# Gate and up products of a SwiGLU layer with a 512-column operand, single banks and the sum of squares one product later

### What is the reference?

```python
def swiglu_ffn(h, w_gate, w_up, w_down):          # FFN_HIDDEN = 2816
    return (jax.nn.silu(h @ w_gate) * (h @ w_up)) @ w_down

for i in range(DEPTH):                             # DEPTH = 4, D_MODEL = 1024, SEQ = 256
    x = x + mixer[i % 3](_rmsnorm(x, attn_norm[i]), ...)
    x = x + swiglu_ffn(_rmsnorm(x, ffn_norm[i]), w_gate[i], w_up[i], w_down[i])
return _rmsnorm(x, final_norm)
```

### Which lines change?

Gate and up products take the form of the down product: high weights times the high and the low x as one operand of 512 columns, then low weights times high x into the second 256 columns. Each output tile then fills a bank by itself, so gate and up have two banks each, and no second pair. VectorE adds the two halves of a bank while it reads it (a reduction over two), and R is multiplied in afterwards: on the gate by VectorE, on silu(gate) for the up factor by GpSimd. The first gate unit takes tiles 0 to 6 of x for both outputs ahead of tile 7. The sums over the partitions come after the first up product instead of after the first gate product, and the split of the fourth unit comes ahead of the guess of rstd. In the latent mixer the shared rotated key is copied to the other 15 heads by one DMA instead of two copies of GpSimd.

```diff
@@ GpSimd
                     pool.wait_ge(f.silu, past + c + 1)
+                    pool.tensor_tensor(tok(buf(2, 512)), tok(buf(2, 512)), both(rstd[:, 0:SEQ]),
+                                       ALU.mult).then_inc(f.scaled, 1)
+                    pool.wait_ge(f.scaled, past + c + 1)
                     pool.wait_ge(f.u_new, past + c + 1)
                     pool.tensor_tensor(buf(3, 512), buf(2, 512), buf(1, 512), ALU.mult).then_inc(f.hid, 1)
...
-                pool.wait_ge(m.krope_new, 1)
-                pool.wait_ge(c.ss, 2)
-                for part, (first, last) in enumerate(((1, HEADS // 2), (HEADS // 2, HEADS))):
-                    pool.tensor_copy(k_all[HD:P, first:last, :],
-                                     k_all[HD:P, 0:1, :].to_broadcast([HD, last - first, SEQ])).then_inc(m.kfill, 1)
-                    pool.wait_ge(m.kfill, part + 1)
@@ ScalarE
+                act.wait_ge(m.krope_new, 1)
+                act.dma_start(k_all[HD:P, 1:HEADS, :],
+                              k_all[HD:P, 0:1, :].to_broadcast([HD, HEADS - 1, SEQ])).then_inc(m.kfill, 16)
...
+                split(b + 3)
                 first_guess(norm, n + 1, 0, SEQ + TOKEN_SUMS[n])
...
-                    split(b + 2 * c + 3)
+                    if c:
+                        split(b + 2 * c + 3)
@@ VectorE
-                model_rstd(n)
+                def sum_halves(dst, b_):
+                    return dve.tensor_reduce(dst, pair(b_).rearrange("p a s -> p s a"), AX_X, ALU.add)
 
                 def gate(c):
-                    dve.wait_ge(unit_used, b + 2 * c + 1)
+                    dve.wait_ge(f.first, 2 * (past + c) + 1)
                     if c:
                         dve.wait_ge(f.silu, past + c)
-                    dve.tensor_tensor(tok(buf(0, 512)), pair(GATE_BANKS[c % 2]), both(R), ALU.mult).then_inc(f.g_new, 1)
+                    sum_halves(buf(0, SEQ), GATE_BANKS[0])
+                    dve.wait_ge(unit_used, b + 2 * c + 1)
+                    sum_halves(buf(1, SEQ), GATE_BANKS[1]).then_inc(f.g_free, 1)
+                    if c == 0:
+                        split(b + 3)
+                        model_rstd(n)
+                    dve.wait_ge(f.g_free, past + c + 1)
+                    dve.tensor_tensor(tok(buf(0, 512)), tok(buf(0, 512)), both(R), ALU.mult).then_inc(f.g_new, 1)
 
                 def up(c):
-                    dve.wait_ge(unit_used, b + 2 * c + 2)
+                    dve.wait_ge(f.first, 2 * (past + c) + 2)
                     if c:
                         dve.wait_ge(f.hid, past + c)
-                    dve.tensor_tensor(tok(buf(1, 512)), pair(UP_BANKS[c % 2]), both(R), ALU.mult).then_inc(f.u_new, 1)
+                    sum_halves(buf(2, SEQ), UP_BANKS[0])
+                    dve.wait_ge(unit_used, b + 2 * c + 2)
+                    sum_halves(buf(3, SEQ), UP_BANKS[1]).then_inc(f.u_new, 1)
...
-                    split(b + 2 * c + 3)
+                    if c:
+                        split(b + 2 * c + 3)
@@ TensorE
-                    pe.wait_ge(m.kfill, h // 8 + 1)
+                    pe.wait_ge(m.kfill, 16)
...
+                def tile(u, b_, a, ks):
+                    for k in ks:
+                        last = halves_product(b_, w_tile(u % 3, a * KT + k), x_tile(k), k == 0, k == KT - 1)
+                    return last
+
+                def whole_tiles(u, banks, first):
+                    pe.wait_ge(lo_done, u + 1)
+                    if first:
+                        for a in range(2):
+                            for k in range(KT - 1):
+                                if a == 0:
+                                    pe.wait_ge(norm.lo, 8 * n + k + 1)
+                                halves_product(banks[a], w_tile(u % 3, a * KT + k), x_tile(k), k == 0, False)
+                        pe.wait_ge(norm.lo, 8 * n + KT)
+                    for a in range(2):
+                        tile(u, banks[a], a, range(KT - 1 if first else 0, KT)).then_inc(unit_used if a else f.first, 1)
+
                 pe.wait_ge(norm.x_new, 8 * n - 2)
                 for c in range(FFN_CHUNKS):
-                    if c >= 2:
-                        pe.wait_ge(f.g_new, past + c - 1)
-                    two_tiles(b + 2 * c, GATE_BANKS[c % 2], x_tile, norm.lo if c == 0 else None, 8 * n)
+                    if c:
+                        pe.wait_ge(f.g_free, past + c)
+                    whole_tiles(b + 2 * c, GATE_BANKS, c == 0)
+                    if c:
+                        pe.wait_ge(f.u_new, past + c)
+                    whole_tiles(b + 2 * c + 1, UP_BANKS, False)
                     if c == 0:
                         model_sums(n)
-                    if c >= 2:
-                        pe.wait_ge(f.u_new, past + c - 1)
-                    two_tiles(b + 2 * c + 1, UP_BANKS[c % 2], x_tile)
```

More of the change, by code:

```diff
@@ L174, in buf, with tok @@
             return scratch[:, i * n:(i + 1) * n]
+        def tok(v):
+            return v.rearrange("p (a s) -> p a s", a=2)
         def both(t):
@@ L253, in trunk @@
         ]
-        ffn = signals("ffn", "g_new u_new silu hid hi lo acc")
+        ffn = signals("ffn", "first g_free g_new u_new silu scaled hid hi lo acc")
         def w_tile(slot, t, n=P):
@@ L1082, in swiglu @@
                 f, b, n, past = ffn, FFN_BASE[i], 2 * i + 1, FFN_CHUNKS * i
-                model_rstd(n)
-                def tok(v):
-                    return v.rearrange("p (a s) -> p a s", a=2)
+                def sum_halves(dst, b_):
+                    return dve.tensor_reduce(dst, pair(b_).rearrange("p a s -> p s a"), AX_X, ALU.add)
                 def gate(c):
-                    dve.wait_ge(unit_used, b + 2 * c + 1)
+                    dve.wait_ge(f.first, 2 * (past + c) + 1)
                     if c:
                         dve.wait_ge(f.silu, past + c)
-                    dve.tensor_tensor(tok(buf(0, 512)), pair(GATE_BANKS[c % 2]), both(R), ALU.mult).then_inc(f.g_new, 1)
+                    sum_halves(buf(0, SEQ), GATE_BANKS[0])
[6 more added lines that the diff above has]
+                    dve.tensor_tensor(tok(buf(0, 512)), tok(buf(0, 512)), both(R), ALU.mult).then_inc(f.g_new, 1)
                 def up(c):
-                    dve.wait_ge(unit_used, b + 2 * c + 2)
+                    dve.wait_ge(f.first, 2 * (past + c) + 2)
                     if c:
                         dve.wait_ge(f.hid, past + c)
-                    dve.tensor_tensor(tok(buf(1, 512)), pair(UP_BANKS[c % 2]), both(R), ALU.mult).then_inc(f.u_new, 1)
+                    sum_halves(buf(2, SEQ), UP_BANKS[0])
+                    dve.wait_ge(unit_used, b + 2 * c + 2)
+                    sum_halves(buf(3, SEQ), UP_BANKS[1]).then_inc(f.u_new, 1)
                 def hid_lo_part(c):
```

### What did one profiled run look like?

The page is one execution under the profiler, slowest core; times in us unless marked ns, Lnnn a source line. Parts: engine busy times, 40 slices in busy tenths (PEclk is TensorE's granted clock), DMA queues, the critical chain, the costliest instruction groups (busy, mean ns, idle before and its releaser), DMA issues.

```text
span 1258.6 us, 21368 instructions
## 1 busy us (share of the span) xinstructions
PE 1214.1 (96%) x8914; PEld 1137.0 (90%) x8914; DVE 759.9 (60%) x861; ACT 616.3 (49%) x827; POOL 265.6 (21%) x276
## 2 busy tenths in 40 slices
PE   8999899999989989999999989999999998999997
PEld 6988899998988889999899889999889888999985
DVE  7676665555587466555547556555556666655543
ACT  6687444443345544444346644444346774444431
POOL 4132511011132251101111241101111325110121
PEclk9999899999999999999999989999999998999998
DMA  8325655454533155455442245555553234554540
GB/s 312 131 101 126 185 177 189 172 201 174 192 115 122 44 182 178 171 197 185 183 168 102 101 159 178 177 190 193 177 171 129 101 111 158 187 182 170 199 167 34
DMA packets 29865, 201.06 MB, mean 160 GB/s; under 512 B 3488, under 2 KB 3616, under 8 KB 6352
## 3 DMA queue, kind: packets, MB, share of 16 engines
q1 hardware_dynamic: 28800, 197.41, 44.1%
q0 software_dynamic: 352, 1.31, 0.7%
q10 hardware_dynamic: 624, 1.04, 0.2%
HBM read 197.91 MB, written 1.84 MB: 159 GB/s over the span
## 4 chain that ended last, share of the span: by engine, by line
PE 80%; POOL 9%; DVE 5%; ACT 4%; issue 1%; DMA 0%; DVEq 0%; POOLq 0%; ACTq 0%
PE bank L1169 17%; PE bank L1170 17%; PE bank L1171 17%; PE bank L1177 13%; PE bank L1178 7%; PE bank L1163 4%; POOL qk_parts L389 3%; POOL sq L316 3%; DVE w_lo L758 2%; POOL sq_sum L320 1%; PE bank L1245 1%; ACT qk_parts L501 1%; ACT w_hi L448 1%; ACT qk_parts L505 1%; DVE x_split L773 1%
## 5 line engine op out<-in xcount | busy, mean ns | idle before, releaser
L758 DVE TENSOR_TENSOR w_lo<-raw,w_hi 128x2048 fp32r<-128x2048 f32 x183 | 428.7, 2343 | 283.9 <-ACT w_hi L448 283.8
L1169 PE MATMUL bank<-x_split,w_hi 128*128 128x256 f32 x1792 | 513.9, 287 | 0.0
L1170 PE MATMUL bank<-x_split,w_hi 128*128 128x256 f32 x1792 | 510.0, 285 | 0.0
L1171 PE MATMUL bank<-x_split,w_lo 128*128 128x256 f32 x1792 | 509.7, 284 | 0.0
L448 ACT ACTIVATE w_hi<-raw 128x2048 fp32r<-128x2048 f32 x183 | 349.3, 1909 | 194.9 <-PE bank L1171 131.8
L1169 PEld LDWEIGHTS bank<-x_split,w_hi 128*128 128x128 f32 x1792 | 347.2, 194 | 4.0 <-issue 2.4
L1170 PEld LDWEIGHTS bank<-x_split,w_hi 128*128 128x128 f32 x1792 | 347.1, 194 | 0.5
L1171 PEld LDWEIGHTS bank<-x_split,w_lo 128*128 128x128 f32 x1792 | 347.0, 194 | 0.0
L1177 PE MATMUL bank<-hid_split,w_hi 128*128 128x512 f32 x704 | 248.9, 399 | 0.0
L1178 PE MATMUL bank<-hid_split,w_lo 128*128 128x256 f32 x704 | 197.7, 281 | 0.0
L1177 PEld LDWEIGHTS bank<-hid_split,w_hi 128*128 128x128 f32 x704 | 132.3, 188 | 32.9
(11 more groups left out here) (166 smaller groups left out, 1187.8 us busy)
## 6 DMA issues: line engine op xcount, KB each, us to landing
raw<-w SPq DMA_DIRECT2D x183, 1024.0 KB, 4.8
raw<-w SPq DMA_DIRECT2D x8, 256.0 KB, 6.5
x<-x_in SPq DMA_DIRECT2D x2, 512.0 KB, 5.4
raw<-w SPq DMA_DIRECT2D x2, 512.0 KB, 8.4
out<-x SPq DMA_DIRECT2D x4, 256.0 KB, 2.6
rel_scratch<-rel_lut POOLq DMA_DIRECT2D x1, 768.0 KB, 11.3
rel_bias<-rel_scratch POOLq DMA_DIRECT2D x2, 256.0 KB, 7.9
scratch<-consts ACTq DMA_DIRECT2D x1, 416.0 KB, 3.5
```

The source lines that it names most:

```text
L758: dve.tensor_tensor(w_lo[slot][:, :], raw[slot][:, :], w_hi[slot][:, :].bitcast(FP32), ALU.subtract).then_inc(lo_done, 1)
L1169: pe.matmul(dst, wh, xh, start=first, stop=False, skip_group_check=True)
L1170: pe.matmul(dst, wh, xl, start=False, stop=False, skip_group_check=True)
L1171: return pe.matmul(dst, wl, xh, start=False, stop=last, skip_group_check=True)
```

### How long did it take before?

| what | value |
|---|---|
| median of three runs | 1259.92 us |
| profiled execution, its own time | 1260.52 us |
| its span | 1258.6 us |
| PE busy | 1214.1 us, 96% |
| VectorE (DVE) busy | 759.9 us, 60% |
| ScalarE (ACT) busy | 616.3 us, 49% |
| GpSimd (POOL) busy | 265.6 us, 21% |
| high part of one unit, ScalarE L448 | 1.909 us |
| silu of one chunk, ScalarE L693 | 0.632 us |
| product of gate and up, GpSimd L332 | 1.342 us |
| chain that ended last | PE 80%, POOL 9%, DVE 5%, ACT 4% |

### Faster or slower?

Run time went up by 3.3%.

The changed kernel takes 1302.26 us, the median of four runs (1300.09 to 1303.44), against 1260.24 us before (four runs, 1258.98 to 1261.05): a ratio of 1.033, 95% interval 1.0315 to 1.035. It is 42 us slower.

The account below looks back on a forecast made before the run. TensorE was taken to bound gate and up, with VectorE becoming its equal after the change. Gains of 4 + 24 us less 4 x 2 us made 20 us, hence 1240 us, range 1228 to 1252.

Parts of the forecast that it names:

- The first gate unit: Gate stage start: the first tile reaches x tile 6 after six products instead of twelve, some 1 us of waiting.
- VectorE's loop: Gate and up stages, per chunk: VectorE's operations and wait for ScalarE make 11.4 us with gaps, against 11.3 for PE.
- The later sums: FFN start: PE's 15.6 us of waits for GpSimd's sum of squares and 2.2 us low clock per layer go, 24 us.
- The strongest way to the other side: Gate and up: reductions or hand-overs make VectorE's loop 12.1 us, PE waits on single banks, about 1266 us; slower: 0.07.
- The late factor R of the norm: Gate and up: late rstd starts VectorE without slack, costing another 1 us per layer.
- The two-matmul product: Gate and up: about 6 ns of 359 go per tile, 8.4 us at most over 1408 tiles, half of it lost.
- The rotated key's copy: Latent mixer: the copy finished long before its first use, so no gain was expected.

### Why was the prediction wrong?

The prediction was 1240 us, from 1228 to 1252; the kernel took 1302.26, slower than the 1260.24 before where 20 us of gain were forecast. The step that failed is the forecast of VectorE's loop, 11.4 us for a chunk (one gate and one up unit of weights, 32 tiles for PE): its sum had no term for GpSimd's product of silu(gate) and up, and the loop took 12.73 us.

**The main cause.** In the changed kernel GpSimd multiplies silu(gate) by up while VectorE makes the low part of a weight unit (a split, a subtraction of 128x2048, the second of two in each chunk). The product takes 3.2 us there and 1.3 when VectorE stands. ScalarE makes the high part of the product's result, and VectorE's next operation, the low part, waits for that: 1.86 us in 40 of the 44 chunks. So the loop through VectorE lasts 12.73 us; PE's 32 tiles took 11.5 before. Three edits of the changed kernel show it: with the product made by VectorE itself, right ahead of the split, the kernel took 1248.6 us; with the split held until the product was done the product took 1.29 us again and the kernel 1286.6; with VectorE making the next chunk's sums ahead of the operation that waits for the product, the product stayed at 3.21 us and the kernel took 1250.6 (the last two are single runs). The later sums are the move of PE's sums over the partitions to behind the first up product; everything else in the change costs 65 us (1302.3 against 1237.4 for the kernel before with the later sums alone), and the first of these edits takes 54 of them away. The other 11 lie in the main in the down stages, which take 293.9 us in four layers after that edit and 282.1 with the later sums alone. Why the last hidden values come late even there was not tested by a run of its own.

The Trainium skill states this in "SBUF — State Buffer", section "SBUF: two separate sides": a GpSimd operation that reads SBUF and a VectorE operation with two SBUF inputs need one shared pair of ports, whoever starts first keeps it for the whole instruction, and the other is blocked. By that rule a product that starts 0.22 us into a split ends one product of 1.30 us after it; the trace nearly agrees, with the end 1.16 us after the split's. It also nearly agrees the other way round: a product that began 0.38 us ahead of a split kept 1.29 us, and the split took 3.06 us instead of 2.29, where the rest of the product alone (0.91 us) would make 3.20. The two rows, GpSimd's and VectorE's:

```profile
159.06 1.29 POOL L338 TENSOR_TENSOR scratch<-scratch 128x512 f32<-128x512 f32 x1
```

```profile
159.44 3.06 DVE L762 TENSOR_TENSOR w_lo<-raw,w_hi 128x2048 fp32r<-128x2048 f32 x1 [1.31 <-ACT w_hi L447]
```

**Point by point.**

- VectorE's loop per chunk was forecast at 11.4 us, about equal to PE's 11.3. This is the step that failed. The sum of VectorE's own operations and of its wait for ScalarE was right or somewhat high: without the wait of 1.86 us the loop would be 10.87, and with VectorE's order changed it was 11.40. But the sum has nothing for GpSimd's product and ScalarE's high part behind it. At 1.3 and 0.63 us both would be over before the second split of 2.28 us ends, and VectorE would wait for nothing. The product, begun 0.22 us into the split, took 3.2 us instead. Before, it ran almost wholly in a pause of 1.32 us that VectorE made while it waited for the weights' high part. With the added sums VectorE comes to that split at 209.15 us, when the high part has been made since 207.51, begins it at once, and the pause is gone.
- The profile of before held the sign: GpSimd's product had a median of 1.297 us, but one of the 44 took 3.207, and squares of one shape took 0.68 us or 2.54. The row (shortest, median and longest in ns):

```profile
L332 POOL TENSOR_TENSOR scratch<-scratch x44: 1292/1297/3207, 160.1 to 1186.8; 128x512 f32<-128x512 f32 x44
```

- The strongest way to the other side was named as a loop of 12.1 us that makes PE wait for single banks, at 1266 us; slower at all was given 0.07. The wait came about, 36 times and 32.2 us. Its cause, taken to be the reductions or hand-overs, was another, and its size too small: the loop took 12.73 us.
- The down stage had no term in the sum. It lost 6.5 us a layer, 26 of the 65 us: a wait of about 4.2 us for the last hidden values, and 2.3 us of lower clock behind it. PE first uses up the 20 tiles of hidden values that are ready, some 7 us, and a VectorE that sets the pace is by then still behind with the last chunk. With the product on VectorE 12 of these 26 us were left, with VectorE's order changed 16.
- The late factor R of the norm was forecast to cost 1 us per layer, as it starts VectorE without slack. With VectorE's order changed PE waited once in each layer for the sums of a bank, 3.2 us in four. That is 0.8 each, near the forecast.
- The later sums were forecast at 24 us, 15.6 of waiting and some 2 us of low clock in each layer. The kernel before with them alone gained 23. This term held.
- The first gate unit was forecast to wait 1 us for x tile 6; PE waited 3.0 us in four layers, 0.75 each. This term held.
- The two-matmul product was forecast at 353 ns a tile against 359. Where its tiles follow each other without a pause PE took 351 ns a tile in the mean of 1247 distances, and 347 in the stretch from 205.04 to 207.81 us, so some 11 us were there (1408 tiles at 8 ns) and not 8.4. Next to none of it was seen in the time: the chunk was 11.51 us with the product on VectorE and 11.40 with VectorE's order changed, both VectorE's loop, and PE's old pace was 11.5.
- The rotated key's copy was forecast to matter nothing, as its result was needed much later. The latent mixer became 3.1 us shorter. Nobody waited for the copy, but GpSimd's copies had run beside VectorE's split, which took longer, and a wait of PE stood behind that.

VectorE's timeline before, at that place, where GpSimd's two copies ran from 361.55 us on, 3.72 us together, and the split took 3.98 us:

```profile
363.43 3.98 DVE L758 TENSOR_TENSOR w_lo<-raw,w_hi 128x2048 fp32r<-128x2048 f32 x1
367.33 1.40 DVE L927 TENSOR_TENSOR k_all<-bank,rstd_c 64x512 f32<-64x512 f32 x2
368.76 0.42 DVE L941 TENSOR_SCALAR ms<-bank 128x256 f32<-128x256 f32 x1
```

After, with the copy made by a DMA, the same split (L762, at 373.32 us) took 2.29, and PE's wait for the mean square behind it fell from 3.6 to 0.9 us. No run undid the DMA alone, so this is not shown by itself; the mixer's 110.05 us in the kernel with only the later sums, and 106.90 in the one with the product on VectorE, which has the DMA, fit it.

### What carries over to other kernels?

When work is added to VectorE, ask not only whether its loop still fits beside TensorE, but which of its pauses go, and what GpSimd did in them: here a GpSimd product that moved from a pause into a 2.28 us VectorE subtraction of two SBUF operands went from 1.3 to 3.2 us. Read the spread of GpSimd's durations for one shape, not the mean alone; here the second value told of a VectorE operation beside it. A collision can be left alone if the operation that needs its result is moved behind other work, which gave back 52 us here. A helper that became the pace-setter also costs time where the next stage begins: 12 to 16 us here in four down stages, even with the line for the product gone.

### What did the runs show of the hardware?

- A 128x512 fp32 product of GpSimd from SBUF took 1.29 to 1.31 us alone and 3.2 us when begun 0.2 us into a 2.28 us VectorE subtraction of two SBUF operands; begun 0.38 us ahead of one, it kept its time and the subtraction took 3.06 us.
- VectorE's reduction of a bank's two halves (512 to 256 columns) took 0.68 us, as long as one elementwise operation of 512 columns.
- The pair of fp32r matmuls of 512 and 256 columns started every 347 to 353 ns, three of 256 columns every 359 to 360.
- PE waits of 0.9 to 1.0 us in nine of eleven chunks left the granted clock at 1.00 over the gate and up stage of 138.7 us. After the one of 4.2 us the granted clock was 0.50 and the matmuls ran at about half their pace for some 5 us.
